# Expert weights in three 4 MB transfers instead of six of 2 MB in a streaming MoE block

## The diff under test

From the third expert on, gate/up weights come in two transfers and down weights in one, each of 4 MB with 32 KB in one piece per partition, instead of four and two of 2 MB with 16 KB per partition. TensorE signals the halves of the gate/up weights instead of the quarters, and waits for halves; the down buffer is given back whole. The first two experts' loads keep their size and count up on the new semaphores; the counts that TensorE waits for are raised by 16 for it.

```diff
--- before.py
+++ after.py
@@ -194,18 +194,14 @@
                 sp.dma_start(BGU[p][0:P:32, :].rearrange("p (g n) -> p g n", g=2),
                              b_gu[e].rearrange("(g j n) -> j g n", g=2, j=4)).then_inc(S_(f"bias_in{p}"), 16)
                 sp.dma_start(BDN[p][0:P:32, :], b_dn[e].rearrange("(j n) -> j n", j=4)).then_inc(S_(f"bias_in{p}"), 16)
-            def gu_part(e, p, parts, through=None):
+            def gu_part(e, p, parts):
                 for q in parts:
-                    if through is not None:
-                        sp.wait_ge(S_(f"gu_read{q}" if q < 3 else "gu_ps"), through)
                     sp.dma_start(GUW[p][:, 2 * q:2 * q + 2, :],
-                                 w_gu[e].rearrange("(p k) n -> p k n", p=P)[:, 2 * q:2 * q + 2, :]).then_inc(S_(f"gu_in{p}{q}"), 16)
-            def dn_part(e, p, parts, through=None):
+                                 w_gu[e].rearrange("(p k) n -> p k n", p=P)[:, 2 * q:2 * q + 2, :]).then_inc(S_(f"gu_in{p}{q // 2}"), 16)
+            def dn_part(e, p, parts):
                 for q in parts:
-                    if through is not None:
-                        sp.wait_ge(S_("dn_read"), through) if q == 0 else sp.wait_ge(S_("d_ps"), through + 1)
                     sp.dma_start(DNW[p][:, 4 * q:4 * q + 4, :],
-                                 w_dn[e].rearrange("(p k) n -> p k n", p=P)[:, 4 * q:4 * q + 4, :]).then_inc(S_(f"dn_in{p}{q}"), 16)
+                                 w_dn[e].rearrange("(p k) n -> p k n", p=P)[:, 4 * q:4 * q + 4, :]).then_inc(S_(f"dn_in{p}"), 16)
             def small_parameters():
                 sp.dma_start(KWT, rep(kn_w)).then_inc(S_("par_in"), 16)
                 sp.dma_start(SIG[:, 0:64], rep(qn_w)).then_inc(S_("par_in"), 16)
@@ -253,7 +249,7 @@
             sp.dma_start(H[NT - 1], x[(NT - 1) * P:, :]).then_inc(S_("res_in"), 16)
             for q in range(4):
                 sp.dma_start(GUW[0][:, 2 * q:2 * q + 2, :],
-                             w_gu[0].rearrange("(p k) n -> p k n", p=P)[:, 2 * q:2 * q + 2, :]).then_inc(S_(f"gu_in0{q}"), 16)
+                             w_gu[0].rearrange("(p k) n -> p k n", p=P)[:, 2 * q:2 * q + 2, :]).then_inc(S_(f"gu_in0{q // 2}"), 16)
             for t in range(NT):
                 sp.wait_ge(S_("h_add"), 2 * t + 2)
                 sp.dma_start(out[t * P:(t + 1) * P, :], H[t]).then_inc(S_("h_out"), 16)
@@ -281,8 +277,12 @@
             dn_part(1, 1, [1])
             def reload(e, p):
                 through = sp.value_load(LASTB[0:1, bass.ds(e - 2, 1)], min_val=0, max_val=MAXB - 1) + 1
-                gu_part(e, p, range(4), through)
-                dn_part(e, p, range(2), through)
+                for half in range(2):
+                    sp.wait_ge(S_("gu_ps" if half else "gu_read"), through)
+                    sp.dma_start(GUW[p][:, 4 * half:4 * half + 4, :],
+                                 w_gu[e].rearrange("(p k) n -> p k n", p=P)[:, 4 * half:4 * half + 4, :]).then_inc(S_(f"gu_in{p}{half}"), 16)
+                sp.wait_ge(S_("d_ps"), through + 1)
+                sp.dma_start(DNW[p], w_dn[e].rearrange("(p k) n -> p k n", p=P)).then_inc(S_(f"dn_in{p}"), 16)
                 sp.wait_ge(S_("y_free"), e - 1)
                 biases(e, p)
             with sp.Fori(1, NE // 2) as r:
@@ -937,29 +937,26 @@
                 if not first:
                     pe.wait_ge(S_("gu_evac"), i)
                 for k in range(KD):
-                    if first_of_expert and k % 2 == 0:
-                        pe.wait_ge(S_(f"gu_in{p}{k // 2}"), rnd)
+                    if first_of_expert and k % 4 == 0:
+                        pe.wait_ge(S_(f"gu_in{p}{k // 4}"), rnd + 16)
                     for j in range(4):
                         rhs = GUW[p][:, k, :].rearrange("p (g n) -> p g n", g=2)[:, :, j * QW:(j + 1) * QW]
                         last = pe.matmul(GPS[32 * j:32 * j + 32, :].rearrange("p (g n) -> p g n", g=2),
                                          XT[:, 32 * k:32 * k + 32], rhs,
                                          start=(k == 0), stop=(k == KD - 1), tile_position=(0, 32 * j), skip_group_check=True)
-                    if k % 2:
-                        last.then_inc(S_(f"gu_read{k // 2}" if k < KD - 1 else "gu_ps"), 1)
+                    if k % 4 == 3:
+                        last.then_inc(S_("gu_read" if k < KD - 1 else "gu_ps"), 1)
             def down(i, p, rnd):
                 pe.wait_ge(S_("at_ready"), i + 1)
                 pe.wait_ge(S_("y_ready"), i + 1)
                 if rnd is not None:
-                    pe.wait_ge(S_(f"dn_in{p}0"), rnd)
-                    pe.wait_ge(S_(f"dn_in{p}1"), rnd)
+                    pe.wait_ge(S_(f"dn_in{p}"), rnd + 16)
                 for k in range(KD):
                     for j in range(4):
                         last = pe.matmul(DPS[32 * j:32 * j + 32, :],
                                          AT[:, 32 * k:32 * k + 32],
                                          DNW[p][:, k, j * QW:(j + 1) * QW],
                                          start=(k == 0), stop=(k == KD - 1), tile_position=(0, 32 * j), skip_group_check=True)
-                    if k == KD // 2 - 1:
-                        last.then_inc(S_("dn_read"), 1)
                 last.then_inc(S_("d_ps"), 1)
             def more_blocks(e, p, before, rnd):
                 last = pe.value_load(LASTB[0:1, bass.ds(e, 1)], min_val=0, max_val=MAXB - 1)
```

## The program it belongs to

```python
def clamped_swiglu_expert(xb, w_gu, b_gu, w_down, b_down):
    gu = xb @ w_gu + b_gu                       # w_gu: 1024 x 2048
    gate = jnp.minimum(gu[:, :D_FF], SWIGLU_LIMIT)
    up = jnp.clip(gu[:, D_FF:], -SWIGLU_LIMIT, SWIGLU_LIMIT)
    act = (up + 1.0) * (gate * jax.nn.sigmoid(gate * SWIGLU_ALPHA))
    return act @ w_down + b_down                # w_down: 1024 x 1024

def moe_ffn(h, router_w, router_b, w_gu, b_gu, w_down, b_down):
    ...
    logits = (ht @ router_w).astype(jnp.float32) + router_b.astype(jnp.float32)
    top_val, top_idx = lax.top_k(logits, TOP_K)
    gates = jax.nn.softmax(top_val, axis=-1)
    ...
    yb = lax.map(run_block, (xb, block_expert)).reshape(n_rows, D)
    y = jnp.zeros((T, D), jnp.float32).at[row_token].add(yb.astype(jnp.float32) * row_gate[:, None])
    return y.reshape(Bsz, S, D).astype(h.dtype)
```

## The kernel as it stood

| | |
|---|---|
| time, median of 3 runs | 1414.39 us (1413.89 to 1414.76) |
| profiled execution, time | 1411.66 us |
| profiled execution, span | 1409.9 us |
| TensorE matmul busy | 1229.7 us (87%) |
| VectorE / ScalarE / GpSimd busy | 512.5 / 215.4 / 322.6 us |
| DMA moved | 446.06 MB, mean 316 GB/s |
| gate/up weight transfers | 128 of 2048 KB, 26.4 us from issue to landing (median) |
| down weight transfers | 64 of 2048 KB, 26.7 us |

### Profiler output for the unedited kernel

One profiled execution on the slowest core, in us unless ns is written; L12 is line 12 of the kernel. 1 busy time (PEld: TensorE's weight loads), 2 busy tenths in 40 slices (PEclk: granted clock), 3 DMA queues, 4 the chain that ended last, 5 costly groups with the idle time before them and its releaser, 6 DMA issues.

```text
span 1409.9 us, 31037 instructions
## 1 busy us (share of the span) xinstructions
PE 1229.7 (87%) x12249; PEld 594.6 (42%) x12250; DVE 512.5 (36%) x1227; ACT 215.4 (15%) x436; POOL 322.6 (23%) x427
## 2 busy tenths in 40 slices
PE   7989988999779988897889799997988677799887
PEld 6865447965543333232324233432433222233333
DVE  1237766542542332233233233332333322233322
ACT  3135655231100000000000000000000000000000
POOL 3000016200322222222222222332222222132222
PEclk9999999899699999899989999999999988999999
DMA  5221010248668999999999999999999999999991
GB/s 187 68 71 60 30 60 1 61 174 352 268 259 340 419 415 417 418 419 416 417 416 416 417 364 389 414 405 416 418 418 416 417 421 422 419 418 360 419 411 27
DMA packets 62018, 446.06 MB, mean 316 GB/s; under 512 B 11584, under 2 KB 32008, under 8 KB 37408
## 3 DMA queue, kind: packets, MB, share of 16 engines
q1 hardware_dynamic: 46384, 428.77, 73.4%
q0 software_dynamic: 15600, 16.81, 5.5%
HBM read 435.11 MB, written 14.81 MB: 319 GB/s over the span
## 4 chain that ended last, share of the span: by engine, by line
DMA 46%; PE 38%; DVE 7%; issue 5%; ACT 2%; SPq 1%; POOL 1%; DVEq 1%; POOLq 1%; ACTq 0%
DMA BDN<-in_expert_b_down 24%; DMA XG<-hn_scratch,IDXC 21%; PE PS L599 18%; PE PS L944 10%; PE PS L957 4%; PE PSC L599 3%; DVE XT L1277 2%; DVE GU L1286 1%; POOL IDXC L368 1%; DMA W<-in_w_in 1%; SPq L194 1%; DVEq L1323 0%; DVE BDN L1302 0%; PE PS L748 0%; DVE GU L1294 0%
## 5 line engine op out<-in xcount | busy, mean ns | idle before, releaser
L944 PE MATMUL PS<-W,XT 128*32 128x512 f32 x5184 | 596.9, 613 | 130.3 <-DVE XT L1277 119.2
L944 PEld LDWEIGHTS PS<-W,XT 128*32 128x32 f32 x5184 | 167.6, 113 | 519.7 <-issue 395.1
L957 PE MATMUL PS<-W,AT 128*32 128x256 f32 x5184 | 294.6, 379 | 1.2 <-DVE AT L1297 1.2
L599 PE MATMUL PS<-W 128*128 128x512 f32 (+7 forms) x1004 | 266.5, 425 | 4.3 <-DVE W L1216 1.9
L957 PEld LDWEIGHTS PS<-W,AT 128*32 128x32 f32 x5184 | 169.3, 110 | 145.9 <-issue 47.8
L599 PEld LDWEIGHTS PS<-W 128*128 128x128 f32 (+2 forms) x1004 | 166.3, 197 | 85.3 <-issue 71.8
L1286 DVE TENSOR_TENSOR GU<-PS,BGU 128x512 f32<-128x512 f32 x81 | 56.0, 692 | 350.2 <-PE PS L944 346.2
L386 POOL DMA_INDIRECT out<-Y,IDXS x81 | 130.2, 1607 | 103.1 <-ACT Y L588 96.2
L588 ACT ACTIVATE Y<-SIG,ident 128x256 f32<-128x256 f32 x81 | 41.2, 508 | 622.6 <-DMA out<-Y,IDXS 596.4
L371 POOL DMA_INDIRECT XG<-hn_scratch,IDXC x82 | 87.7, 1070 | 73.1 <-POOL IDXC L368 68.0
L382 POOL COPY IDXS<-IDX 128x1 uint32 (+1 forms) x81 | 15.2, 188 | 365.8 <-DMA out<-Y,IDXS 365.7
(11 more groups left out here) (236 smaller groups left out, 611.8 us busy)
## 6 DMA issues: line engine op xcount, KB each, us to landing
W<-in_expert_w_gate_up SPq DMA_DIRECT2D x128, 2048.0 KB, 26.4
W<-in_expert_w_down SPq DMA_DIRECT2D x64, 2048.0 KB, 26.7
W<-in_w_in SPq DMA_DIRECT2D x9, 1024.0 KB, 6.2
W<-in_x SPq DMA_DIRECT2D x8, 512.0 KB, 4.9
W<-in_w_in SPq DMA_DIRECT2D x2, 1040.0 KB, 5.3
W<-in_w_out SPq DMA_DIRECT2D x1, 2048.0 KB, 7.6
W<-in_w_out SPq DMA_DIRECT2D x2, 1024.0 KB, 9.7
out<-W SPq DMA_DIRECT2D x4, 512.0 KB, 11.2
```

The source lines that it names most:

```text
L599: return pe.matmul(o, l, r, start=st, stop=sp_)
L944: last = pe.matmul(GPS[32 * j:32 * j + 32, :].rearrange("p (g n) -> p g n", g=2), XT[:, 32 * k:32 * k + 32], rhs, start=(k == 0), stop=(k ...
L957: last = pe.matmul(DPS[32 * j:32 * j + 32, :], AT[:, 32 * k:32 * k + 32], DNW[p][:, k, j * QW:(j + 1) * QW], start=(k == 0), stop=(k == KD ...
```

## On the chip

Change in run time: +9.3%.

| | before | changed |
|---|---|---|
| time, median | 1414.14 us (1410.38 to 1414.76, 4 runs) | 1544.39 us (1538.65 to 1550.13, 4 runs) |
| ratio, 95% interval | 1 | 1.0933 (1.0909 to 1.0957) |
| profiled span | 1409.9 us | 1544.5 us |
| TensorE matmul busy | 1229.7 us (87%) | 1279.7 us (83%) |
| mean DMA rate | 316 GB/s | 289 GB/s |

The account below looks back on a forecast made before the run. Weight loads (30 us per expert) and TensorE (27 us) were taken to run neck and neck; slower gathers make 40 us per expert instead of 31, +270 us over 30 experts, taken as 250: 1660 us, range 1460 to 1750.

Parts of the forecast that it names:

- A row waits behind whole pieces.: On the 16 shared DMA engines, each gather or scatter row queues behind a weight piece, 0.63 us for 16 KB.
- shared by bytes: Rival at the DMA engines: sharing by bytes keeps gathers at 10 us, leaving 1411 us; chances 0.06 faster, 0.12 within 0.2%.
- The halves cost at most some 2 us of TensorE work per expert, mostly hidden.: At TensorE's weight waits: later, coarser arrival costs at most some 2 us per expert, mostly hidden behind queued transfers.
- The excess doubles from 7 to 14 us, so a scatter takes 18 us.: On the DMA engines: pieces twice as long double the 7 us above an unloaded scatter's 3.84 us, giving 18 us.
- Eight rows per engine, each behind a piece.: On each DMA engine: eight gather or scatter rows each queue behind a 0.63 us piece, about the 7 us excess.
- The gather closes a cycle of about 20 us.: Between blocks: a gather plus 2 us of transpose, index copy and issue takes about 20 us, against 10.3 to 12.2.
- the sum: Per expert: 29 us of loading cover 1.5 blocks at 20 us, the other block runs at 10.5: about 40 us.
- 40 us per expert instead of 31, +250 us.: Over 30 experts the longer time per expert gives +270 us at full effect, taken as 250 for one-block experts.

## Review

### Why the forecast direction was right and its size too large

**Main cause.** With 32 KB pieces every scatter and gather waits longer on the DMA engines, which the weights share. A scatter that landed in about 11 us beside 16 KB pieces took 15.6 us beside 32 KB pieces, and a gather 13.9 instead of 10.0 us (medians of those on the chain that ended last; 14.8 in the two shown above). The blocks went by about 17 us apart while weights loaded, the buffer for the next expert came free later, and the DMA engines then stood without weights, mostly for 6 to 9 us at a time. After 450 us these gaps came to 18 with 125.6 us in all, where the kernel before had none of more than 1 us: nearly the whole of the 130 us. Shown by two pairs of runs: with 16 KB pieces and all the other parts of the change the kernel took 1413.3 us instead of 1544.4; with gathers and scatters left out it took 1342.9 us with 32 KB pieces and 1345.3 us with 16 KB pieces.

**"A row waits behind whole pieces."** Right. A scatter's latency grew by 7.6 piece times from 8 to 16 KB and by 7.5 from 16 to 32 KB (8.67, 10.97, 15.59 us at pieces of 309, 611 and 1225 ns). In the packet records the rows of a scatter, eight on each engine, lay 0.37, 0.64 and 1.30 us apart at these pieces, and 0.12 us apart where the weight queue was idle. Had the engines shared by bytes, neither would have moved. The Trainium skill, page "DMA: Bandwidth & Descriptors", section "Queues, rings and completion order", says that each DMA engine goes round its queues and switches only after a whole packet. The runs agree: a weight piece of 32 KB is one packet, and a scatter with 9 packets per engine pays 7.5 piece times.

**"The halves cost at most some 2 us of TensorE work per expert, mostly hidden."** Right: with the halves alone the ratio was 1.002 (1.0008 to 1.0032), 2 to 3 us in all.

**"The excess doubles from 7 to 14 us, so a scatter takes 18 us."** Mis-sized: it took 15.6 us, an excess of 11.8. The forecast took all of the excess over an unloaded scatter (3.8 us) for waiting behind pieces, though its own eight pieces of 0.63 us make only 5.0 of the 7 us. Carried down to a piece of no length, the measured line gives 10.97 - 7.5 x 0.611 = 6.4 us, so 2.6 of the 7 us come with a busy DMA system whatever the piece, and only 4.6 doubled. The packet records put these 2.6 us ahead of the first row: it moved 4.8 to 5.0 us after the issue beside pieces of 8, 16 and 32 KB alike, and 2.2 us after it in the unloaded scatter. What the scatter waits for there stays open.

**"Eight rows per engine, each behind a piece."** Right for the scatter, wrong for the gather. A scatter posts 9 packets per engine, eight rows and one packet of 4 bytes, and a gather only 3. With the scatters left out a gather took 8.6 to 9.1 us beside 32 KB pieces; the 14.8 us of the changed kernel hold the wait behind scatters on the same queue: the first packet of a gather moved 8.8 us after the issue (median), and 4.2 us with the scatters left out.

**"The gather closes a cycle of about 20 us."** This step failed, in size and in name. While weights loaded, blocks were 16.8 us apart where the chain ran over gathers and 17.7 us apart where it ran over scatters. The scatter is the stronger chain: with only the gathers left out the kernel still took 1482.7 us, with only the scatters left out 1371.1 us. The forecast had priced the scatter's latency but built the sum on the gather.

**"40 us per expert instead of 31, +250 us."** Measured: (1544.4 - 1414.1) / 30 = 4.3 us per expert. With 17 us for 20 the same sum gives 29 / 17 = 1.7 blocks under load and 0.8 x 10.5 = 8.4 us behind them, 37.4 us instead of 31, some +190 us. The rest, about 60 us, is put down to the sum's sharp switch between loading and not loading: it lets the DMA engines idle for all of a block at nearly every expert, where they had 18 gaps, 4.2 us per expert in the mean. Of 76 spacings between successive block transposes in the changed kernel after 450 us only 26 lay between 15.5 and 18 us and 16 between 13 and 15.5 (1 and 2 before). That the mixed blocks account for the whole of it was argued, not tested.

**A cost not forecast.** TensorE's gate/up matmuls took 656 ns in the mean instead of 613, 49 us more over the kernel, at a mean granted clock of 0.915 instead of 0.951. From 700 to 756 us, where TensorE waited for gathers again and again, it was 0.82, a mix of the two levels 2.4 and 1.2 GHz, and the gate/up product after one such wait took 9.85 us instead of 7.1. With the same 32 KB pieces but no gathers and scatters the clock was 0.956 and the matmul 613 ns: the lower clock goes with the waits. With only the gathers left out, TensorE waited ahead of the down products instead, and there the down matmuls were the slow ones (426 ns in the mean instead of 379) and those of gate/up were not (597 ns). How much of the 49 us lay on the path was not separated.

### What to carry to other kernels

When small transfers share the DMA engines with a bulk stream, the bulk stream's piece per partition sets their latency: price a small transfer at its packets per engine times the time of one piece, plus a part that does not scale (here an estimate of some 5 us: 15.6 less 9 x 1.225 for the scatter, 8.8 less 3 x 1.225 for the gather alone), and compare that with the cycle it must fit into. Here 16 KB was the best of three sizes: at 32 KB a scatter no longer fitted the 10 to 12 us of a block, at 8 KB it fitted with room that nobody needed, the full DMA engines ran 1.2% slower (406 instead of 411 GB/s) and the kernel took 1427.0 us. Count the packets of every operation on the small queue before naming the one that binds; the scatter that adds to the output had three times those of the gather.

### What the runs showed of the hardware

- A scatter with add had 144 packets and a gather 48 for about as many bytes (the queue moved 8.9 MB in the run that kept the scatters, 8.5 MB in the one that kept the gathers).
- An 8 KB piece occupied an engine for 309 ns, 16 KB for 611 ns, 32 KB for 1225 ns: above 16 KB there is nothing left to gain in rate. With the gathers and scatters left out the weight stream ran from 700 to 850 us at 418 GB/s with 32 KB pieces and 419 with 16 KB.
- A row of 1 KB of a scatter with add occupied an engine for 101 ns (median), a gather's packet of 4 KB for 159 ns.
- Leaving out the gathers and scatters was worth 66 us even at 16 KB (1411.4 us for the kernel before in that series of runs, 1345.3 us), although shorter waits for them (8 KB pieces) were worth nothing. The indirect queue's packets take 5.5% of the 16 engines' time over the span, 78 us: where the DMA engines are full, that is a price of its own. That it explains the 66 us is a reading of the queue's share, not a run.
